# Attention scores with keys on the partitions, half of them inside the last scan step, and a weight ring of 17 places

**Profiler page.** How to read it: one execution, slowest core, us unless ns; L and a number is a source line. 1 busy time by engine, 2 the same in 40 slices (tenths; PEclk the granted TensorE clock), 3 DMA queues, 4 the chain that set the end, 5 groups by cost and what they waited for, 6 DMA issues and landing times.

```text
span 730.9 us, 19905 instructions; the slowest of 8 cores (715.5 to 730.9 us)
## 1 busy us (share of the span) xinstructions
PE 582.2 (80%) x8980; PEld 508.3 (70%) x8980; DVE 303.7 (42%) x750; ACT 234.3 (32%) x511; POOL 130.9 (18%) x87
## 2 busy tenths in 40 slices
PE   1539969999849678999998996878765776877977
PEld 0118859989748578788885475778765776877976
DVE  0539536245699589845443643212102111312201
ACT  2314397676847601011124323211103102311101
POOL 2000145535435423254320000000000000000000
PEclk9968988799979669999999567889998987677787
DMA  8960845626866700646665916899999999599791
GB/s 242 336 211 17 234 124 162 200 88 196 291 187 222 230 2 1 181 139 205 201 202 170 318 66 224 252 326 297 306 325 347 312 326 315 176 323 326 254 302 60
DMA packets 30469, 158.89 MB, mean 217 GB/s; under 512 B 3760, under 2 KB 4528, under 8 KB 19504
## 3 DMA queue, kind: packets, MB, share of 16 engines
q1 hardware_dynamic: 30384, 157.61, 67.6%
HBM read 157.30 MB, written 0.29 MB: 216 GB/s over the span
## 4 chain that ended last, share of the span: by engine, by line
PE 62%; DVE 14%; issue 10%; DMA 6%; ACT 5%; SPq 3%; POOL 0%; DVEq 0%; POOLq 0%
PE ps L511 18%; PE ps L512 15%; DMA w_raw<-in_hyb 6%; DVE blocks_inv L1600 3%; DVE sub_prod L1597 3%; PE ps L541 3%; PE ps L518 3%; PE ps L519 2%; PE ps L520 2%; PE ps L655 2%; PE ps L800 2%; PE ps L823 2%; PE ps L958 2%; PE ps L802 1%; ACT blocks L1200 1%
## 5 line engine op out<-in xcount | busy, mean ns | idle before, releaser
L511 PE MATMUL ps<-h_win,ring 128*64 128x72 f32 x1792 | 142.3, 252 | 20.0 <-issue 14.1
L512 PE MATMUL ps<-h_win,ring 128*64 128x72 f32 x1792 | 142.4, 252 | 17.5 <-issue 17.5
L511 PEld LDWEIGHTS ps<-h_win,ring 128*64 128x64 f32 x1792 | 139.4, 161 | 21.5 <-issue 21.5
L512 PEld LDWEIGHTS ps<-h_win,ring 128*64 128x64 f32 x1792 | 139.4, 161 | 19.2 <-issue 19.2
L1939 POOL TENSOR_TENSOR mod_acc<-mod_acc,mod_blk 128x1024 f32<-128x1024 f32 x28 | 67.3, 2405 | 141.4 <-ACT mod_blk L1159 139.1
L512 PE MATMUL ps<-mid,ring 128*64 128x72 f32 x704 | 51.8, 237 | 8.2 <-issue 8.2
L511 PE MATMUL ps<-mid,ring 128*64 128x72 f32 x704 | 51.8, 237 | 8.2 <-issue 8.2
L512 PEld LDWEIGHTS ps<-mid,ring 128*64 128x64 f32 x704 | 49.7, 147 | 10.7 <-issue 10.7
L511 PEld LDWEIGHTS ps<-mid,ring 128*64 128x64 f32 x704 | 49.7, 147 | 7.0 <-issue 6.8
L1424 DVE SCALAR_TENSOR_TENSOR gate<-ps,vec,gate 128x71 f32<-128x71 f32 x88 | 21.6, 287 | 73.5 <-ACT gate L1334 72.8
L1853 DVE RECIPROCAL rstd_post<-rstd_post 128x72 f32<-128x72 f32 x4 | 2.4, 603 | 99.4 <-ACT rstd_post L1313 99.4
(11 more groups left out here) (303 smaller groups left out, 1388.5 us busy)
## 6 DMA issues: line engine op xcount, KB each, us to landing
ring<-in_up SPq DMA_DIRECT2D x44, 1024.0 KB, 8.8
pe_blk<-in_mod_w SPq DMA_DIRECT2D x48, 512.0 KB, 7.2
ring<-in_down SPq DMA_DIRECT2D x32, 704.0 KB, 6.4
mod_blk<-in_mod_w SPq DMA_DIRECT2D x32, 512.0 KB, 5.7
ring<-in_sc_in SPq DMA_DIRECT2D x12, 1024.0 KB, 11.1
mod_raw_a<-in_mod_w SPq DMA_DIRECT2D x8, 1024.0 KB, 24.8
q_raw<-in_hyb SPq DMA_DIRECT2D x6, 1024.0 KB, 9.7
w_raw<-in_hyb SPq DMA_DIRECT2D x5, 1024.0 KB, 9.5
```

Of the source, the lines that this page charges most:

```text
L511: mm(dst[0:H64], w[:, 0:H64], x, start=start, stop=stop)
L512: return mm(dst[H64:P], w[:, H64:P], x, start=start, stop=stop)
```

**Timings so far.**

| | before |
|---|---|
| time, median of 3 | 730.22 us (730.09 to 750.04) |
| profiled execution, its own time | 732.64 us |
| its span, slowest core | 730.9 us (eight cores: 715.5 to 730.9) |
| mean granted TensorE clock, slowest core | 0.854 |
| PE, DVE, ACT, POOL busy | 582.2, 303.7, 234.3, 130.9 us |
| DMA moved | 158.89 MB, mean 217 GB/s |
| ring loads of 1024 KB | 64 (4 out, 44 up, 12 convolution in, 4 convolution out) |
| ring loads of 704 KB | 32 (down) |
| first ring load issued, last | 391.3 us, 709.5 us |

**Reference program.**

```python
def hybrid_mixer(h, hc, w_in, w_out, ...):
    p = h @ w_in                                  # keys, values, queries, gates
    pc_kv = hc @ w_in[:, :KV_COLS]                # the context's keys and values
    ...
    o_lat, _ = bidir_deltanet(lat_in, ctx_in)     # two gated delta scans, one per direction
    a_lat = dn_output(o_lat, ...)                 # rms norm per head, gated
    q_lat, k_lat = ...                            # rms norm, rotary embedding
    ...
    b_lat = blocked_attention(q_lat, k_all, v_all)   # gqa_softmax
    return concatenate([a_lat, b_lat]) @ w_out

def gqa_softmax(q, k, v):                         # 8 query heads, 2 key heads of 64, 768 keys
    s = einsum('bqkgd,bskd->bkgqs', qg, k) * ATT_HD ** -0.5
    return einsum('bkgqs,bskd->bqkgd', softmax(s, axis=-1), v)

def reference(...):
    for layer in range(2):
        mod = split(silu(c) @ mod_w[layer] + mod_b[layer], 6)
        h = modulate(rms_norm(x, ...), mod[0], mod[1])
        y = hybrid_mixer(h, hc, ...) if layer == 0 else short_conv_mixer(h, ...)
        x = x + mod[2] * rms_norm(y, ...)
        h = modulate(rms_norm(x, ...), mod[3], mod[4])
        x = x + mod[5] * rms_norm(conv_ffn(h, ...), ...)   # silu(conv(h @ up_a)) * (h @ up_v) @ down
    return x
```

**Modification.** The scores are formed as keys by queries, 128 keys at a time, for two query heads of both key heads at once. The largest of a query is found in two steps: over the six key blocks on VectorE, and then over the partitions by a transpose, a reduction and a product that lays the result on all partitions. It is subtracted, the exponentials are taken in place, and the sums over the keys and the weighted values are products of TensorE. The normalization comes at the end, as a product with the reciprocal sums. The first half (r = 0) of the scores is formed inside the last scan step; the other half follows. The values are no longer split in two parts. The ring has 17 places of 1 MB in place of 9, and its first loads wait for other events. A fifth modulation vector is computed early by ScalarE and GpSimd rather than by TensorE in the scan. The semaphores of all loads are shared under the names `load0` to `load16`; the loads of the early modulation blocks are spread differently over the projection units.

Removed code of more than five lines in a row, that of the old attention, is left out here; it stands in the listing above.

```diff
-RING = 9
+RING = 17
...
-MOD_EARLY = 4
+MOD_EARLY = 5
 N_MOD = KC * len(MOD_VECS)
 MOD_PE = KC * MOD_EARLY
 MOD_GAP = 5
+MOD_KV = 28
...
+        PT = [view(region(f"PT{g}", NT * A_GROUP * NQ, a0), "p (n t) -> p n t", t=A_GROUP * NQ) for g, a0 in enumerate((88, 96))]
+        Vt = view(region("Vt", NT * P, 104), "p (n t) -> p n t", t=P)
+        mxT = [region(f"max_part{g}", 2 * NQ, 120 + 0.75 * g) for g in range(2)]
+        mrow = region("max_of_row", 16, 121.5)
+        rden = [region(f"rden{r}", 2 * NQ, 112 + r) for r in range(2)]
 
 
         ring = [place(f"ring{i}", KC * UW, F32, a0) for i, a0 in
-                enumerate([slot_at[i] for i in (0, 2, 3, 5, 4)] + [R + 8 * K * i for i in range(4)])]
+                enumerate([slot_at[i] for i in (0, 2, 3, 4, 5)] + [R + K * a for a in (0, 8, 16, 24, 56, 64, 72, 80)]
+                          + [slot_at[1]] + [R + K * a for a in (32, 40, 48)])]
...
         def in_scan(s, part):
 
             first = MOD_PE + KC * s + 2 * part
-            return range(first, first + 2) if 1 <= s <= 5 else range(0)
+            return range(first, first + 2) if 1 <= s <= 4 else range(0)
...
+        def scores_of(g):
+            return PS[:, 2 * g * 512:(2 * g + 2) * 512].rearrange("p (b x) -> p b x", b=2)[:, :, 0:3 * 2 * NQ]
+
+        def max_bank(g, n, o=0):
+            return bank(5 if g else 7, n, 256 + o)
...
                 if u == 1:
-                    sp.wait_ge(sem("Vatr"), 1)
+                    sp.wait_ge(sem("XF"), 2 * NT)
+                if u == 4:
+                    sp.wait_ge(sem("oe"), 2)
+                if u == 13:
+                    sp.wait_ge(sem("on"), 2 * HEADS)
+                if u == 14:
+                    sp.wait_ge(sem("att_out"), 2)
...
-                sp.dma_start(ring[u % RING][:, 0:src.shape[1]], src).then_inc(sem(f"ring{u % RING}"), 16)
+                sp.dma_start(ring[u % RING][:, 0:src.shape[1]], src).then_inc(sem(f"load{u % RING}"), 16)
...
+            def values_turned():
+                pe.wait_ge(sem("XF"), 2 * NT)
+                for n in range(NT):
+                    i = tr(bank(2 + n // 4, P, P * (n % 4)), av[:, n * P:(n + 1) * P], ident)
+                i.then_inc(sem("Vatr"), 1)
+            def att_scores(r):
+                if r:
+                    pe.wait_ge(sem("sub"), 2)
+                else:
+                    pe.wait_ge(sem("rope"), N_ROPE)
+                    pe.wait_ge(sem("Va"), 1)
+                for n in range(NT):
+                    for g in range(A_KV):
+                        p = slice(HD * g, HD * (g + 1))
+                        i = mm(bank(2 * g + n // 3, 2 * NQ, 2 * NQ * (n % 3)), ak[p, n * P:(n + 1) * P],
+                               aq[p, 2 * r:2 * r + 2, :].rearrange("p t q -> p (t q)"), start=True, stop=True)
+                        if n == NT - 1:
+                            i.then_inc(sem("sc"), 1)
+            def max_turned(r, g):
+                pe.wait_ge(sem("mx"), 2 * r + g + 1)
+                if g and not r:
+                    pe.wait_ge(sem("vn1"), NT)
+                for t in range(2):
+                    i = tr(max_bank(g, P, P * t)[0:NQ], mxT[g][:, t * NQ:(t + 1) * NQ], ident)
+                i.then_inc(sem("mt"), 1)
+            def max_rows(r, g):
+                pe.wait_ge(sem("mr"), 2 * r + g + 1)
+                for t in range(2):
+                    c = 4 * r + 2 * g + t
+                    i = mm(max_bank(g, NQ, NQ * t), mrow[0:NQ, c:c + 1].to_broadcast([NQ, P]), ident[0:NQ, 0:NQ], start=True, stop=True)
+                i.then_inc(sem("mb"), 1)
+            def att_out(r):
+                for g in range(A_KV):
+                    pe.wait_ge(sem("expd"), 2 * r + g + 1)
+                if r:
+                    pe.wait_ge(sem("att_out"), r)
+                else:
+                    pe.wait_ge(sem("vn0"), NT)
+                    pe.wait_ge(sem("osd"), 1)
+                for what in range(2):
+                    for n in range(NT):
+                        for g in range(A_KV):
+                            p = slice(HD * g, HD * (g + 1))
+                            w, b = (Vt[:, n, p], bank(6, 2 * NQ, 2 * NQ * r)) if what else (ones[:, 0:HD], bank(4 + r, 2 * NQ))
+                            i = mm(b[p], w, PT[g][:, n, 2 * NQ * r:2 * NQ * (r + 1)], start=n == 0, stop=n == NT - 1)
+                    i.then_inc(sem("pv"), 1)
             for s in range(NT):
                 k, more = 2 * s, s < NT - 1
                 for d in range(2):
                     residual(k + d)
+                if not more:
+                    values_turned()
...
                 scores(k + 1)
+                if not more:
+                    mod_columns(len(MOD_VECS) - 1)
+                    att_scores(0)
...
+                if not more:
+                    for g in range(A_KV):
+                        max_turned(0, g)
...
+            for g in range(A_KV):
+                max_rows(0, g)
             for h in range(HEADS):
                 pe.wait_ge(sem("osq"), h + 1)
                 i = mm(bank(6, NQ, h * NQ), ones, tmp[h][:, 0:NQ], start=True, stop=True)
             i.then_inc(sem("Vatr"), 1)
...
+            att_scores(1)
+            att_out(0)
+            for g in range(A_KV):
+                max_turned(1, g)
+            for g in range(A_KV):
+                max_rows(1, g)
+            att_out(1)
...
+                if s == NT - 1:
+                    act.wait_ge(sem("Vatr"), 1)
+                    nc.scalar.activation(Vt[:, :, :].rearrange("p n t -> p (n t)"), PS[:, 2 * 512:2 * 512 + ALL], ACT.Copy).then_inc(sem("Va"), 1)
...
+            def exponentials(r, g):
+                act.wait_ge(sem("sub"), 2 * r + g + 1)
+                p = PT[g][:, :, 2 * NQ * r:2 * NQ * (r + 1)]
+                nc.scalar.activation(p, p, ACT.Exp, scale=HD ** -0.5).then_inc(sem("expd"), 1)
             act.wait_ge(sem("oe"), 2)
             for h in range(HEADS):
                 nc.scalar.activation(tmp[h][:, 0:NQ], oT[:, h, :], ACT.Square).then_inc(sem("osq"), 1)
+            for g in range(A_KV):
+                exponentials(0, g)
             act.wait_ge(sem("Vatr"), 2)
             nc.scalar.activation(onorm[:, :], bank(6, HEADS * NQ), ACT.Sqrt, scale=1.0 / DK, bias=eps[:, :]).then_inc(sem("osd"), 1)
-            nc.scalar.activation(Vh[:, :, :].rearrange("p n t -> p (n t)"), bank(4, ALL), ACT.Copy).then_inc(sem("osd"), 1)
             nc.scalar.activation(warm[:, :], eps[:, :], ACT.Exp)
...
+            for g in range(A_KV):
+                exponentials(1, g)
...
+            def largest(r, g):
+                dve.wait_ge(sem("sc"), 2 * r + g + 1)
+                if r:
+                    dve.wait_ge(sem("mt"), g + 1)
+                V.tensor_reduce(mxT[g][:, :], scores_of(g).rearrange("p b (n q) -> p q b n", q=2 * NQ), AX.XY, ALU.max).then_inc(sem("mx"), 1)
+            def row_max(r, g):
+                dve.wait_ge(sem("mt"), 2 * r + g + 1)
+                V.tensor_reduce(mrow[0:NQ, 4 * r + 2 * g:4 * r + 2 * g + 2], max_bank(g, 2 * P)[0:NQ].rearrange("p (t k) -> p t k", k=P),
+                                AX.X, ALU.max).then_inc(sem("mr"), 1)
+            def lowered(r, g):
+                dve.wait_ge(sem("mb"), 2 * r + g + 1)
+                V.tensor_copy(mxT[g][:, :], max_bank(g, 2 * NQ)).then_inc(sem("ml"), 1)
+                dve.wait_ge(sem("ml"), 2 * r + g + 1)
+                m = mxT[g][:, :]
+                shape = [P, 3, 2 * NQ]
+                for b in range(2):
+                    i = V.tensor_tensor(PT[g][:, 3 * b:3 * b + 3, 2 * NQ * r:2 * NQ * (r + 1)],
+                                        scores_of(g)[:, b, :].rearrange("p (n q) -> p n q", q=2 * NQ),
+                                        m.unsqueeze(1).to_broadcast(shape), ALU.subtract)
+                i.then_inc(sem("sub"), 1)
+            def reciprocal_sums(r):
+                dve.wait_ge(sem("pv"), 2 * r + 1)
+                V.reciprocal(rden[r][:, :], bank(4 + r, 2 * NQ)).then_inc(sem("rden"), 1)
+            def attended(r):
+                dve.wait_ge(sem("pv"), 2 * r + 2)
+                dve.wait_ge(sem("rden"), r + 1)
+                V.tensor_tensor(mix[:, HEADS + 2 * r:HEADS + 2 * r + 2, :].rearrange("p t q -> p (t q)"), bank(6, 2 * NQ, 2 * NQ * r),
+                                rden[r][:, :], ALU.mult).then_inc(sem("att_out"), 1)
...
+                if not more:
+                    for g in range(A_KV):
+                        largest(0, g)
...
-            dve.wait_ge(sem("osd"), 2)
-            V.tensor_tensor(Vl[:, :, :].rearrange("p n t -> p (n t)"), bank(4, ALL),
-                                f32(Vh[:, :, :]).rearrange("p n t -> p (n t)"), ALU.subtract).then_inc(sem("Va"), 1)
...
+            for g in range(A_KV):
+                row_max(0, g)
+            for g in range(A_KV):
+                lowered(0, g)
             delta_out()
+            for g in range(A_KV):
+                largest(1, g)
+            reciprocal_sums(0)
```

(103 more changed lines are left out.)

23 lines of the change are left out of this document (8 added, 15 removed).

**Outcome.** The kernel now needs 1.3% less time.

The changed kernel takes 720.77 us as the median of four runs (715.65 to 721.85), the kernel before 730.15 us beside it. The ratio is 0.9868, with a 95% interval of 0.9823 to 0.9913: 9.4 us faster, and 28 us later than forecast. The profiled execution of the changed kernel took 715.65 us, its span on core 3 is 713.2 us; it is the fastest of the four, and the profiled execution before took 732.64 us, so the stages add up to more than the 9.4 us.

The account below looks back on a forecast made before the run. The second half was taken as bound by the weight stream and what starts it late. 730 less 30 (waits for weights) less about 7 gave 693 us, range 682 to 710.

Parts of the forecast that it names:

- 53.1 us of waits: TensorE behind L511 and L512, second half: read as waiting for weights after DMA pauses; about 30 us expected back.
- The ring's places: Second half: seventeen places keep loads running through attention and norm boundaries; about 30 of the 53 us back.
- 391 and 279: Weight stream: from 391 us without a pause, 279 us at 323 GB/s, the last load landing near 672 us.
- Attention: Last scan output to output projection: 40.9 us to 30, saving 11, part only letting TensorE run into the weights earlier.
- The last scan step: End of scan: gains transposes and scores of about 7 us, loses eight modulation blocks of 1 us each; nothing net.
- The fifth modulation vector: Modulation blocks: eight of 1 us each leave the last scan step; no cost named elsewhere.
- The clock: Rival, after 434 us: denser TensorE at 0.65 takes 290 us for 225, ending near 730; within 2% had chance 0.05.

**Why the prediction was wrong.**

**The main cause: TensorE's waits in the output part were not waits for weights.** The prediction read 53.1 us of waits at the ring's products, which the profile puts down to "issue", as waiting for the weight stream, and expected a ring of 17 places to give 30 of them back. After the change 55.5 us of such waits are left on core 3. When TensorE was made to take all its weights from one place loaded once, with the whole stream still running, 53.3 us of waits stayed and the ratio to the kernel before was 0.9831; when 79 of the 96 loads were left out, 2.4 us stayed and the kernel took 648.5 us. So the waits need the stream and don't need the weights.

They are waits for TensorE's own instructions. On every core, before and after the change, these waits fall on one place in every 256 instructions, and TensorE goes on a median 1.4 us after a 16 KB transfer of the instruction queue has landed. While the weights stream, that transfer starts a median 3.9 us after TensorE has entered the block of 256; without the stream it starts after 0.25 us. That the transfers stand behind the weights in the same DMA engines is the explanation that fits; the traces show the late start and not the queue.

The Trainium skill says on its page "Runtime: NRT & Kernel Launch", section "Instruction fetch mechanics", that an engine's instructions are refilled in 16 KiB blocks of 256 by a DMA queue of the sequencer's own, at a cost that is mostly hidden. The trace agrees on the block (70 transfers of 16 KB on core 3 of the changed kernel) and on the 256. The cost was hidden with most of the stream left out, 2.4 us of such waits, and not beside it, some 55.

The step that failed is the reading of these 53.1 us as waits for weights. The DMA queue did pause before the change (a share of 0.27 and 0.22 from 420 to 440 us), but with nine places, too, every unit had landed at least 5.4 us before its first product. A pause of the DMA queue is not a wait of the engine behind it. This step took 30 us of the forecast with it.

**The ring's places** were to bring these 30 us. With nine places in the changed kernel the ratio was 0.9906 in place of 0.9868: 2.8 us, not separated from nothing. The stream does end earlier (last load asked for at 681.0 us in place of 709.5; the forecast had it land at 672, though its own 391 and 279 make 670). But the end of the kernel doesn't hang on that load: TensorE works for over 26 us after it was asked for.

**Attention** was to fall from 40.9 to 30 us. It fell to 23.1 (median of the cores, from 38.5): right in direction, short by some 7 us. The forecast named 24 products per half at a clock of 0.50 and gave them no price; the clock was 0.70 in this stretch, and the second half's 24 products take 5.07 us in the chain. Which part of the 30 us was too long is therefore not known.

**The last scan step** was to cost nothing net, with the first half's scores against the eight blocks that leave. The scan takes 122.1 us where it took 125.9. That step held, with a little more gained than forecast.

**The fifth modulation vector** was counted only where it left, eight blocks of 1 us of TensorE in the scan. Where it arrived it was given no price: the second step that failed. The stretch of the window projections grew from 38.2 to 50.8 us, and the scan's start moved by 12 us. One cause is shown. GpSimd's sums, 2.4 us each, hold VectorE's steps in the elimination (for the matrix inverses) up one for one: a step beside a sum takes 2.4 us, the others 0.40 on the mean. Before the change 7 steps were held up on a core, after it 11, and the elimination went from 62.8 to 71.6 us. Without the vector's seven sums 4 are held up, the elimination takes 57.6 us, the scan starts 4.9 us earlier, and the ratio falls from 0.9868 to 0.9769. The other 7 us of the late start were not settled. Loading the query weights earlier, for which TensorE was seen to wait 14.2 us, brought nothing by itself (0.9864), since VectorE was as late.

The Trainium skill has this on its page "SBUF — State Buffer", section "Who interferes with whom": a VectorE instruction with two SBUF inputs contends with a GpSimd instruction that reads SBUF, for a port pair that is held as an exclusive lock. The trace agrees: four sums and four steps side by side, each some 2.4 us.

**The clock** was the rival for no gain, with 0.65 in a denser output part. It did not happen: 0.92 there on core 3, against 0.83 on core 0 before, and from 690 to 700 us TensorE was busy throughout at 1.00. The higher clock came with shorter products, but with no more than some 3 us of the output part's gain of 8.6. In the profiled execution of the changed kernel with only the query weights loaded earlier, the clock there was 0.84 (median of the cores; 0.91 in the changed kernel). TensorE was busy 220.5 us in place of 209.5 and waited 46.7 in place of 54.5, and the part took 283.3 us in place of 280.2, against 288.8 before. So most of what came off the products came back as waits for instructions. Why the clock was higher was not settled; runs of kernels with 17 places had 0.84 to 0.91 there and 279 to 283 us.

So of the forecast 37 us, 30 stood for waits that the change left as they were, and 12 us without a price were spent ahead of the scan. Against that the profiled executions show 15.5 us from attention, 3.8 from the scan and 8.6 from the output part; by the medians of the runs the kernel is 9.4 us faster.

**What to carry to other kernels.**

Before a wait is put down to a load, compare when the load landed with when its data was first used; if it had landed long before, look at what else falls into the wait, the engine's own instruction transfers first. Where a kernel of many small instructions runs beside a full weight stream, fewer instructions per byte of weights may be worth more than more buffers (this was not tried here). Work moved to an idle GpSimd is not free while VectorE does operations on two tensors: look at VectorE's durations beside it.

**What the runs showed of the hardware that was not expected.**

- Beside a full weight stream TensorE waits for its own code. With the stream running, the 16 KB transfer of the next block starts a median 3.9 us after TensorE has entered a block of 256 instructions, and on core 3 28 of the 44 blocks of the output part came with a wait of 0.4 to 3.7 us; in all the waits are about 55 us of 720. With the DMA engines idle it starts after 0.25 us, and 40 us passed at full load (460 to 500 us, with 79 of the 96 loads left out) with no wait at all.
- Faster products need not shorten such a stretch: between two profiled executions with 17 places, at a clock of 0.91 and of 0.84, TensorE was busy 11 us less in the first, and the output part was only 3 us shorter.
- An engine with idle time can hold up another: an elementwise step of VectorE that takes 0.32 us alone takes 2.35 to 2.48 us beside a GpSimd sum.
